# Raw 32-bit weights as the stationary operand of a hybrid layer's small products

**Profiler page.** One profiled execution on the slowest core, in us unless ns is written; L12 is line 12 of the kernel. 1 busy time (PEld: TensorE's weight loads), 2 busy tenths in 40 slices (PEclk: granted clock), 3 DMA queues, 4 the chain that ended last, 5 costly groups with the idle time before them and its releaser, 6 DMA issues.

```text
span 554.6 us, 8860 instructions; the slowest of 8 cores (542.1 to 554.6 us)
## 1 busy us (share of the span) xinstructions
PE 487.4 (88%) x3224; PEld 435.5 (79%) x3224; DVE 362.2 (65%) x452; ACT 241.1 (43%) x334; POOL 199.8 (36%) x120
## 2 busy tenths in 40 slices
PE   0889479759999997999996979898999999989787
PEld 0766368658988886889986969898788898879777
DVE  1577983795898899989557472846557201395964
ACT  2667724732425443255072533427322212358562
POOL 0101403450533534335579895964100000033330
PEclk9997699987999999999998989999999999999798
DMA  8999156716344532556504040220042243657850
GB/s 231 316 276 271 47 160 196 210 42 190 115 138 143 175 115 79 162 178 200 181 2 152 0 151 3 78 77 2 0 152 75 78 143 105 199 180 230 267 188 19
DMA packets 80698, 76.61 MB, mean 138 GB/s; under 512 B 1360, under 2 KB 79632, under 8 KB 80656
## 3 DMA queue, kind: packets, MB, share of 16 engines
q1 hardware_dynamic: 80656, 76.05, 45.0%
HBM read 75.79 MB, written 0.26 MB: 137 GB/s over the span
## 4 chain that ended last, share of the span: by engine, by line
PE 56%; DVE 15%; issue 9%; DMA 7%; POOL 5%; ACT 4%; SPq 3%; DVEq 0%; ACTq 0%; POOLq 0%
PE PS L434 12%; PE PS L435 11%; PE PS L436 11%; DMA wraw_more<-w_mod 5%; PE PS L447 4%; PE PS L448 4%; DMA wraw<-w_in 3%; PE PS L515 3%; SPq L414 3%; ACT wsplit L808 2%; DVE wsplit L1086 2%; PE PS L716 2%; POOL wsplit L1459 2%; PE PS L499 2%; PE PS L531 2%
## 5 line engine op out<-in xcount | busy, mean ns | idle before, releaser
L1459 POOL TENSOR_TENSOR wsplit<-wraw,wsplit 128x2048 fp32r<-128x2048 f32 x21 | 98.3, 4683 | 209.1 <-ACT wsplit L808 209.1
L808 ACT ACTIVATE wsplit<-wraw 128x2048 fp32r<-128x2048 f32 (+1 forms) x58 | 97.3, 1679 | 23.2 <-DMA wraw<-w_in 11.6
L1086 DVE TENSOR_TENSOR wsplit<-wraw,wsplit 128x2048 fp32r<-128x2048 f32 (+1 forms) x37 | 71.3, 1935 | 23.3 <-ACT wsplit L808 22.2
L434 PE MATMUL PS<-hT,wsplit 128*128 128x512 f32 (+1 forms) x192 | 71.3, 371 | 12.4 <-DVE wsplit L1086 11.1
L436 PE MATMUL PS<-hT,wsplit 128*128 128x512 f32 (+1 forms) x192 | 69.7, 363 | 0.0
L435 PE MATMUL PS<-hT,wsplit 128*128 128x512 f32 (+1 forms) x192 | 69.7, 363 | 0.0
L434 PE MATMUL PS<-wsplit,hT 128*128 128x256 f32 x192 | 56.2, 293 | 0.0
L435 PE MATMUL PS<-wsplit,hT 128*128 128x256 f32 x192 | 55.0, 286 | 0.0
L436 PE MATMUL PS<-wsplit,hT 128*128 128x256 f32 x192 | 54.9, 286 | 0.0
L434 PEld LDWEIGHTS PS<-hT,wsplit 128*128 128x128 f32 x192 | 37.6, 196 | 19.4 <-issue 14.3
L447 PE MATMUL PS<-wsplit,hown 128*128 128x256 f32 x192 | 47.4, 286 | 5.7 <-POOL wsplit L1459 3.7
(11 more groups left out here) (253 smaller groups left out, 1145.6 us busy)
## 6 DMA issues: line engine op xcount, KB each, us to landing
wraw<-w_in SPq DMA_DIRECT2D x35, 1024.0 KB, 6.2
wraw<-w_mod SPq DMA_DIRECT2D x10, 1024.0 KB, 9.9
wraw<-w_f SPq DMA_DIRECT2D x8, 512.0 KB, 6.3
wraw<-w_b SPq DMA_DIRECT2D x8, 512.0 KB, 4.2
xt<-tokens SPq DMA_DIRECT2D x3, 1024.0 KB, 12.4
wraw<-w_br_hgrn SPq DMA_DIRECT2D x3, 1024.0 KB, 6.4
wraw<-w_br_attn SPq DMA_DIRECT2D x3, 1024.0 KB, 7.1
wraw<-w_out SPq DMA_DIRECT2D x3, 1024.0 KB, 5.4
```

The costliest lines, as they stand in the source:

```text
L434: mm(dst, xh, yh, start=first, stop=False)
L808: f(split_buffer(m)[:, 0, :, 0:w], wraw[RAW[n]][:, :, 0:w], ACT.Copy).then_inc(hi_ready, 1)
L1086: v.tensor_tensor(s[:, 1, :, 0:w], wraw[RAW[n]][:, :, 0:w], s[:, 0, :, 0:w].bitcast(F32), ALU.subtract).then_inc(lo_dve, 1)
L1459: g.tensor_tensor(s[:, 1, :, :], wraw[RAW[n]][:], s[:, 0, :, :].bitcast(F32), ALU.subtract).then_inc(lo_pool, 1)
```

**Starting point.**

| measure | us |
| --- | --- |
| time, median of 3 runs (553.12 to 558.69) | 556.14 |
| profiled execution, slowest core | 554.6 |
| TensorE / VectorE / ScalarE / GpSimd busy | 487.4 / 362.2 / 241.1 / 199.8 |
| first modulation product starts | 26.82 |
| first gate product starts | 63.45 |
| TensorE busy, 125 to 275 us (heads 1 to 7, first keys) | 146.36 |
| TensorE busy, 275 to 378 us (keys) | 91.46 |
| TensorE busy, 443 to 497, 497 to 519 and 519 to 555 us (tail) | 51.93, 21.32 and 27.99 |

**Reference program.**

```python
mod = silu(c) @ w_mod + b_mod                       # shift, scale, gate
h = rms(x, norm_gain) * (1 + scale) + shift         # hc of the context likewise
k, v, i, f, b, q, hq, zA, zH, gates = split(h @ w_in)   # k v i f b also of hc
o_a = (softmax(q1 k1^T) - lam * softmax(q2 k2^T)) v     # q, k normalised, rotated
o_h = scan(hq, f, i) + flip(scan(flip(hq), flip(b), flip(i)))   # state 128x128 a head
ya = rms(o_a, subln_g) * 0.8 * silu(zA); yh = rms(o_h, hgrn_g) * silu(zH)
y = (gA * (ya @ w_br_attn) + gH * (yh @ w_br_hgrn)) @ w_out
return x + gate * y
```

**Modification.** Every product of 64 or fewer tokens (modulation, hq, q, zH, zA, gA, gH, v, wbh, wba, wo) takes the raw unit as stationary operand, as `i` did. Its splits, copies and joins are gone; results stand in PSUM already transposed. f and b of a head share one unit of 256 columns; f, b and k are still split, upper by ScalarE, lower by VectorE alone. The host lays every unit out so that a partition reads 8 KB in one piece. Four raw buffers serve up to the keys, three more from the scores on. The keys' norm reads PSUM directly; the column sums for the output gate are made in place in the raw buffer. In the tail wbh stands between the token sums, ahead of v, and `keep_clock` is gone.

```diff
-            def product(what, u, both):
-                o = OWN.index((what, u))
-                m = split_index(what, u)
-                lo_wait(pe, m)
...
-                for k in range(KB):
-                    mm(dst, both(k), split_buffer(m)[:, 0, k, :], start=(k == 0), stop=False)
-                    last = mm(dst, both(k), split_buffer(m)[:, 1, k, :], start=False, stop=(k == KB - 1))
-                last.then_inc(prod_ready, 1)
+            def plain(n, dst, rhs):
+                raw_wait(pe, n)
+                w = wraw[RAW[n]]
+                for cb in range(2):
+                    for k in range(KB):
+                        last = mm(dst(cb), w[:, k, cb * P:(cb + 1) * P], rhs(k, cb), start=(k == 0),
+                                  stop=(k == KB - 1))
+                last.then_inc(plain_used, 1)
...
+                plain(index("mod", u), dst, lambda k, cb: cc[:, k, :])
...
+                plain(index(what, u), columns_of(ps[3 + OWN.index(what) % 2], u), lambda k, cb: hown[:, k, :])
...
-                src, w = unit_source(n)
-                sp.dma_start(wraw[RAW[n]][:, :, 0:w], src).then_inc(raw_in[RAW[n]], 16)
+                src = a["w_fb"][u] if what == "fb" else a["w_units"][SHARED.index((what, u))]
+                sp.dma_start(wraw[RAW[n]][:].rearrange("p k c -> p (k c)"), src).then_inc(raw_in[RAW[n]], 16)
...
             for d in range(KB):
                 token_sums(d, KB + d, wTh, wTl)
+                if d == 1:
                     norm_sums(0)
+                if d >= 4:
+                    if d == 4:
+                        pe.wait_ge(y_ready, 1)
+                    plain(index("wbh", d - 4), columns_of(ps[3], d - 4), by_block(yH))
+            pe.wait_ge(sum_copied, 2 * KB)
             for u in range(4):
+                plain(index("v", u), columns_of(ps[6], u),
+                      lambda k, cb: sumA[:, k, (2 * u + cb) * TOK:(2 * u + cb + 1) * TOK])
+            norm_sums(1)
+            pe.wait_ge(y_ready, 2)
             for u in range(4):
+                plain(index("wba", u), columns_of(ps[4], u), by_block(yA))
+            pe.wait_ge(y_ready, 3)
+            for u in range(4):
+                plain(index("wo", u), columns_of(ps[7 if u == 3 else 5], u), by_block(mT))
```

More of the change, by code:

```diff
@@ L38 @@
 UC = 256
-RING = 3
+RING = 4
 SLOTS = 3
@@ L66 @@
 MOD = [("mod", u) for i in range(D // UC) for u in (i, D // UC + i)]
-TAIL = units_of("v", "wbh", "wba", "wo")
-OWN = MOD + units_of("hq", "q", "zH", "zA", "gA", "gH") + TAIL
-FINISHED = ("hq", "q", "zH", "zA", "gA", "gH", "gv", "i", "wbh", "wba", "wo")
+OWN = ("hq", "q", "zH", "zA", "gA", "gH")
+TAIL = units_of("i", "wbh", "v", "wba", "wo")
 def first_steps():
[L74 to L79, removed]
+    steps, own = [], iter(units_of(*OWN))
     def product():
-        what = next(own)
-        step("own", *what)
-        waiting.append(what)
+        steps.append(("own",) + next(own))
     for h in range(HEADS):
-        step("f", h)
+        steps.append(("f", h))
         product()
@@ L90, in first_steps @@
             product()
-        step("b", h)
+        steps.append(("b", h))
         product()
@@ L95, in first_steps @@
         if h > 0:
-            step("scan", h - 1)
+            steps.append(("scan", h - 1))
         if h == 4:
-            step("qss")
+            steps.append(("qss",))
         if h == 5:
-            step("qrot")
+            steps.append(("qrot",))
     for i in range(KBLOCKS):
-        step("k", i)
+        steps.append(("k", i))
         if i == 1:
-            step("scan", HEADS - 1)
+            steps.append(("scan", HEADS - 1))
         if i % 3 == 2:
@@ L109, in first_steps @@
         if 2 <= i < 2 + LEVELS + 1:
-            step("intra", i - 2)
+            steps.append(("intra", i - 2))
     product()
-    steps.append(("join",) + waiting.pop())
     return steps
@@ L125 @@
         UNITS.append(("k", _s[1] // 3))
-UNITS += units_of("gv", "i")
+FIRST_GV = len(UNITS)
+UNITS += units_of("gv")
+FIRST_TAIL = len(UNITS)
 UNITS += TAIL
[L129 to L142, removed]
-BEFORE = [max((m for m in range(n) if RAW[m] == RAW[n]), default=None) for n in range(len(UNITS))]
[L146 to L156, removed]
+SPLIT = [n for n, (m, u) in enumerate(UNITS) if m in ("fb", "k")]
+PLAIN = [n for n, (m, u) in enumerate(UNITS) if m not in ("fb", "k", "gv")]
+LATE = (4, 0, 1, 2, 3, 5, 6)
+RAW = [n % RING if n < FIRST_GV else n - FIRST_GV if n < FIRST_TAIL else LATE[(n - FIRST_TAIL) % len(LATE)]
+       for n in range(len(UNITS))]
+BEFORE = [max((m for m in range(n) if RAW[m] == RAW[n]), default=None) for n in range(len(UNITS))]
+SHARED = [s for s in UNITS if s[0] != "fb"]
 class Chain:
@@ L286, in hybrid_layer @@
         kT = place("kT", [P, HEADS, T], offset=KT)
-        sumA = [place(f"sumA{k}", [P, HEADS, 2, TOK], F32R, offset=o) for k, o in enumerate(
-            [KT + 4096 * i for i in range(4)] + [scans + 4096 * i for i in range(3)] + [HT + 40960])]
+        sumA = place("sumA", [P, KB, HO], offset=KT)
         sq = place("sq", [P, HO], offset=KT + 16384)
@@ L305, in hybrid_layer @@
         x_in = [sem(f"x_in{i}") for i in range(TILES // 2)]
[L306 to L310, removed]
+        raw_in = [sem(f"raw_in{i}") for i in range(len(wraw))]
+        hi_ready, lo_ready, plain_used = sem("hi_ready"), sem("lo_ready"), sem("plain_used")
         dve_chain, act_chain, pool_chain = sem("dve_chain"), sem("act_chain"), sem("pool_chain")
@@ new lines, in hybrid_layer, with index, raw_wait, plain_wait @@
+        gacc_ready, gv_ready, gate_done = sem("gacc_ready"), sem("gv_ready"), sem("gate_done")
+        o_copied, oss_ready, oroot_ready = sem("o_copied"), sem("oss_ready"), sem("oroot_ready")
+        y_ready = sem("y_ready")
+        out_ready, out_done = sem("out_ready"), [sem("out_done0"), sem("out_done1")]
+        def index(*unit):
+            return UNITS.index(unit)
+        def raw_wait(eng, n):
+            eng.wait_ge(raw_in[RAW[n]], 16 * RAW[:n + 1].count(RAW[n]))
+        def plain_wait(eng, *unit):
+            eng.wait_ge(plain_used, PLAIN.index(index(*unit)) + 1)
@@ L354, in h_wait, with split_index @@
+        def split_index(*unit):
+            return SPLIT.index(index(*unit))
         def h_wait(eng, k):
             eng.wait_ge(h_odd if k % 2 else h_even, k // 2 + 1)
-        def raw_wait(eng, n):
-            eng.wait_ge(raw_in[RAW[n]], 16 * RAW[:n + 1].count(RAW[n]))
-        def index(*unit):
-            return UNITS.index(unit)
-        def split_index(*unit):
-            return SPLIT.index(index(*unit))
-        def split_buffer(m):
-            return wsplit[m % SLOTS] if m < FIRST_TAIL else wtail[(m - FIRST_TAIL) % len(wtail)]
@@ L399, in _ @@
                              ).then_inc(x_in[i], 16)
-            for n in range(len(UNITS)):
+            for n, (what, u) in enumerate(UNITS):
                 before = BEFORE[n]
-                if before is not None:
-                    if before in SPLIT:
-                        lo_wait(sp, SPLIT.index(before))
-                    elif before in PLAIN:
-                        sp.wait_ge(plain_used, PLAIN.index(before) + 1)
-                    else:
-                        sp.wait_ge(gacc_ready, UNITS[before][1] + 1)
-                if RAW[n] >= RING and n >= len(MOD):
-                    sp.wait_ge(sum_ready, KB if RAW[n] == RING else 2 * KB)
-                src, w = unit_source(n)
-                sp.dma_start(wraw[RAW[n]][:, :, 0:w], src).then_inc(raw_in[RAW[n]], 16)
-                if UNITS[n] == ("f", 0):
+                if before in SPLIT:
+                    sp.wait_ge(lo_ready, SPLIT.index(before) + 1)
+                elif before in PLAIN:
+                    sp.wait_ge(plain_used, PLAIN.index(before) + 1)
+                elif before is not None:
+                    sp.wait_ge(gv_ready, UNITS[before][1] // 2 + 1)
+                elif RAW[n] == RING:
+                    sp.wait_ge(hk_ready, 2 * TILES)
+                elif RAW[n] > RING:
+                    sp.wait_ge(sum_ready, KB)
+                src = a["w_fb"][u] if what == "fb" else a["w_units"][SHARED.index((what, u))]
+                sp.dma_start(wraw[RAW[n]][:].rearrange("p k c -> p (k c)"), src).then_inc(raw_in[RAW[n]], 16)
+                if (what, u) == ("fb", 0):
                     sp.dma_start(masks[:], a["masks"]).then_inc(masks_in, 16)
                     sp.dma_start(lamq[:], a["lam"].rearrange("p (i d) -> p i d", d=DH)).then_inc(lam_in, 16)
-                if UNITS[n] == ("v", 0):
-                    sp.wait_ge(hk_ready, 2 * TILES)
+                if (what, u) == ("i", 0):
                     sp.dma_start(xo[:], a["x_own"]).then_inc(xo_in, 16)
@@ L451, in mod_product @@
-            def mod_product(u):
-                o = OWN.index(("mod", u))
-                m = split_index("mod", u)
-                lo_wait(pe, m)
-                if o >= 2:
-                    pe.wait_ge(prod_copied, o - 1)
```

(273 more changed lines are left out.)

336 lines of the change are left out of this document (83 added, 253 removed).

**Predicted.** The prediction took TensorE to bound the kernel where the change acts. From 556 us it took 6 for the stretch through the heads and 3 for the keys, added 11 and 4 for the tail: 562 us, range 546 to 581.

**Effect.** New time over old: 1.2562, so slower.

The changed kernel takes 700.15 us (698.15 to 703.07, 4 runs) against 557.41 us of the kernel before in the same comparison: a ratio of 1.2562, interval 1.2501 to 1.2623. It is slower by a quarter, and 119 us beyond the upper end of the range. In the profile the busy times of VectorE, ScalarE and GpSimd fell from 362.2, 241.1 and 199.8 us to 211.9, 126.9 and 72.9 us, and TensorE's rose from 487.4 to 592.0.

A forecast was written before the change was run, and what follows sets the result against it.

The forecast's parts named there:

- the waits on splits that would go: TensorE's waits for split weights, 11.1 and 3.7 us, would go, as would 5.9 us on the first decays.
- The step that failed: First gate product to end of head 7: 196 us of work against some 200 elapsed, removed stalls just paying for dearer products.
- the stretch that the prediction read as without a gap: Heads from 125 to 275 us before the change: TensorE busy 146 of 150 us, successive heads following without a gap.
- The gain of 6 us: From the start to the end of head 7: about 6 us saved.
- The price of the new products: Raw-stationary products with 64 columns: 3.57 us a weight unit instead of 2.24, so 1.3 us more TensorE time each.
- Twelve tail products: Products in the tail, raw weights stationary: about 13 us more TensorE time in all.
- The modulation: Stage before the heads: TensorE's own limit, eight units 10 us dearer, first gate product at about 59 us instead of 63.
- The tail's clock: Tail: the dummy products that kept the clock up are gone, for which 4 us were added.
- the tail's term: Tail: dearer products and an exposed norm of about 10 us end it about 11 us later, plus 4 us for the clock.
- The keys' term: Key stage: 3 us won from a freed GpSimd, net of its five dearer products.
- The way to the other side: Early and key-stage waits all vanish, each worth 10 us, and the tail hides its norm better: end near 545 us.

**Why the prediction was wrong.**

The prediction was 562 us, 6 more than before; the changed kernel took 700.15. Its sum held TensorE's own work and the waits on splits that would go.

- **The main cause, which the prediction did not see: ScalarE's order in the heads.** ScalarE works through its program in order, and the change has it split the gate weights of head h+3 (write their rounded upper part) right behind the copies of head h. That unit's load can only start when TensorE has freed a raw buffer with its last own-token product before a scan, and that scan needs a copy which stands behind the split in ScalarE's program. So in five heads TensorE waited 7 to 9 us for a load that it did not need yet, and in the first two 12.7 and 15.3 us. With the splits alone put two units ahead instead of three, loads and buffers unchanged, the kernel took 601.08 us instead of 700.15: 99 of the 142.7 us lost. The lower splits on VectorE moved with them, but those only wait for ScalarE's. A head fell from 34.4 us (first gate products at 203.67 and 238.07) to 23.3 us.
- **The step that failed** is "I count 196 us of work against some 200 elapsed before: the removed stalls just pay for the dearer products". The work was counted on TensorE alone, on the silent condition that the other engines deliver in time once they have less to do. Less to do was no guarantee: ScalarE was busy 18% of the span and still last, since it stood 35 us at one split. The queue of a lightly loaded engine had to be followed instruction by instruction, with what each waits for. From the first gate product to the first key product the changed kernel took 293.08 us, 69.8 of them idle, at a mean clock of 0.81. With the splits two units ahead it took 198.67 us, busy throughout: within 3 us of the count. The kernel before took 199.09 there, 16.4 of them idle, mostly in waits for splits and first decays (one, 3.3 us at 219.0, in the stretch that the prediction read as without a gap). TensorE's busy time there grew by 16.0 us from the kernel before to the mended one: the stalls did just pay for the dearer products. The gain of 6 us that the prediction put into its sum doesn't follow from its own parts: 59 for 63 and 196 for 200 make 8. With the splits moved, dummy products in the tail and wider modulation products all together, the gain up to the last scan products is 3.5 us.
- **The price of the new products was right.** The prediction took 3.57 us a unit from products of that form in the kernel before; after, they took 3.52 to 3.57 at full clock. (Twelve tail products at 1.3 us more make 16 us, not the 13 that it gives.) A head without a wait rose from 20.8 us (gate products of successive heads start at 150.66 and 171.47 before) to 23.3 with the splits mended: two products at 1.3 us more.
- **The modulation was mis-sized: 18.6 us.** The prediction had the first gate product start at about 59 us, at the same 3.57 us for each unit. With two columns streaming the units took 6.43 us at clock 0.53, and the gate products began at 78.29. With 64 columns in the same products they began at 58.95 and the kernel took 681.53 us. The price came from products with 64 columns at full clock; for two columns it held only in the first unit (3.47 us), and the clock that followed was not in the sum.
- **The tail's clock was mis-sized: 26.6 us instead of 4.** The dropped dummy products had been allowed 4 us, the price of a clock that soon comes back, as in the kernel before: there wba begins at half clock and is back at full within 6 us (records 0.41 us long from 522.44 to 526.70, 0.28 from 527.33 on). The new products took 27.55 us for wba and the same for wo, at 0.50 throughout. With dummies in the two gaps they took 14.24 and 14.25, and the kernel 673.59 us. The other part of the tail's term, 11 us for dearer products and an exposed norm, came out in size: with the dummies the stretch from the second head's scores to the end takes 171.1 us against 160.0. Its parts were not measured apart.
- **The keys' term was right in sign, and in size by luck**: predicted 3 us shorter, measured 2.9. A wait of 3.2 us for ScalarE and half clock behind it were still in the stretch; with the splits two units ahead it is 7.9 us shorter. Whether the freed GpSimd did that, as the prediction says, no run shows.
- **The way to the other side** that was named, the early waits and the key stage's waits vanishing and the tail hiding its norm, to end near 545 us, was at most half there once all three causes were taken away: up to the last scan products it takes 3.5 us less than before, in the keys 7.9 us less, in the tail 11.1 us more. The kernel then takes 556.55 us, the time of the kernel before (ratio 1.0001). Dropping the splits bought back what the dearer products and the norm cost, and no more.

On the gate the Trainium skill's page "TensorE: Matmul & The Clock Gate", in "HAM oscillation — how this bites in real kernels", describes waits for loads between short bursts of products, after each of which the burst begins at the low clock. The heads agree: 40 us of waits of 7 to 9 us, each followed by products at 0.43 us in place of 0.23. The same page, in "What's actually happening", ties the clock to how busy TensorE has been lately. If that is read as the profile's busy time, the tail does not agree: busy 27.54 of 27.70 us, and the clock at 0.50 from end to end.

**What to carry to other kernels.**

When a change takes work from a helper engine, follow that engine's program in order: a prefetch put far ahead in it waits for a buffer, and everything behind it waits too, so a shorter lead can be the faster one. Price a narrow product at both clock levels, and ask what TensorE did before it: here a stream of 64-column raw products kept the clock that it found. A price from one stage holds in another only with that stage's clock.

**What was not expected of the hardware.**

- Sixty-four columns against a raw 32-bit stationary unit held full clock for 17.83 us behind dense work, and stayed at half clock for 27.55 us behind the 8.0 us of the norm and for as long again behind a further wait of 1.9 us. The kernel before, with 256 columns of the one-pass type, recovered from its gap of 2.85 us in 6 us. Which of these differences decides, no run shows.
- With two columns the clock fell to 0.53 in a stretch in which TensorE was busy 45.05 of 45.05 us; with 64 it was 0.99. A unit took 3.47 us at full clock with two columns (the first, at 24.48) and 3.52 with 64, so the added columns cost 0.05 us.
- The gains of three separate causes added up: 144.3 us singly, 143.6 together, where single runs differ by up to 4.9 us.
